# One weight block of 124 is fetched as 120 rows and 8 rows

### What is the reference?

```python
n = rms_norm(h, g_mix)
z = n @ w_in                       # q, k, v, conv b, c, h, two gates
y_attn = sliding_window_sink_attention(q, k, v, sinks) @ w_attn_o
y_conv = gated_short_conv(ch, cb, cc, conv_w) @ w_conv_o
h = h + (sigmoid(ga) * y_attn + sigmoid(gc) * y_conv) @ w_out
h = h + memory_cross_attention(rms_norm(h, g_xattn), mem_n, w_xq, w_xkv, w_xo)
gu = rms_norm(h, g_ffn) @ w_gate_up          # 2048 x 11264
h = h + (silu(gu[:, :5632]) * gu[:, 5632:]) @ w_down
out = rms_norm(h, g_final)
```

### What was edited?

The block that begins at slot 200 (of 0, 2, ..., 246) is fetched by two transfers instead of one: rows 0 to 119 count on the block's usual semaphore, rows 120 to 127 on one of their own, for which TensorE also waits. The 120 rows go to 15 DMA engines with 8 rows each, the 8 rows to 8 engines with one row each; a usual block gives each of the 16 engines 8 rows. All other blocks and all work on the data stay as they are.

```diff
+UNEVEN = 200
...
+        s_rest = sem("last_rows_of_uneven_block_loaded")
...
+                if n == UNEVEN:
+                    rows = ring[:, n % RING:n % RING + PER, :].rearrange("p a w -> p (a w)")
+                    sp.dma_start(rows[0:120, :], stored(n)[0:120, :]).then_inc(s_loaded[n % RING // PER], 16)
+                    sp.dma_start(rows[120:P, :], stored(n)[120:P, :]).then_inc(s_rest, 16)
+                    continue
                 sp.dma_start(ring[:, n % RING:n % RING + PER, :].rearrange("p a w -> p (a w)"), stored(n)
                              ).then_inc(s_loaded[n % RING // PER], 16)
...
             def narrow(n, tiles, width, left, bk):
 
                 pe.wait_ge(*loaded(n))
+                if n == UNEVEN:
+                    pe.wait_ge(s_rest, 16)
```

### What does the profiler show before the change?

How to read it: one execution, slowest core, us unless ns; L and a number is a source line. 1 busy time by engine, 2 the same in 40 slices (tenths; PEclk the granted TensorE clock), 3 DMA queues, 4 the chain that set the end, 5 groups by cost and what they waited for, 6 DMA issues and landing times.

```text
span 805.1 us, 6788 instructions; the slowest of 8 cores (800.7 to 805.1 us)
## 1 busy us (share of the span) xinstructions
PE 628.7 (78%) x2662; PEld 257.9 (32%) x2662; DVE 88.6 (11%) x195; ACT 70.0 (9%) x134; POOL 0.2 (0%) x4
## 2 busy tenths in 40 slices
PE   3799888767879999997897766867666678687777
PEld 1343233223228853533432222212222243222223
DVE  1203000302006640102100000000000001000001
ACT  2003010202013310103110000000000000000000
POOL 0000000000000000000000000000000000000000
PEclk9999998998777888889797898899999989878787
DMA  9999999999999999999999999999999999999991
GB/s 273 328 334 331 330 331 339 334 339 342 336 340 337 341 335 341 337 336 341 337 340 340 339 337 339 339 339 338 341 339 337 341 339 339 339 341 341 341 324 67
DMA packets 19858, 264.95 MB, mean 329 GB/s; under 512 B 2290, under 2 KB 2930, under 8 KB 3572
## 3 DMA queue, kind: packets, MB, share of 16 engines
q1 hardware_dynamic: 19392, 263.99, 97.0%
q10 hardware_dynamic: 436, 0.53, 0.2%
HBM read 263.99 MB, written 0.52 MB: 329 GB/s over the span
## 4 chain that ended last, share of the span: by engine, by line
DMA 65%; PE 32%; issue 1%; ACT 1%; DVE 1%; SPq 0%; DVEq 0%; ACTq 0%
DMA ring<-weights 65%; PE bank L385 11%; PE bank L578 6%; PE bank L410 5%; PE bank L397 2%; PE bank L448 2%; PE bank L462 2%; PE bank L443 1%; PE bank L468 1%; PE bank L561 1%; PE bank L655 0%; PE bank L544 0%; PE bank L717 0%; SPq L346 0%; ACT L860 0%
## 5 line engine op out<-in xcount | busy, mean ns | idle before, releaser
L410 PE MATMUL bank<-ring,x_t 128*64 128x512 f32 (+1 forms) x960 | 229.0, 628 | 95.5 <-DMA ring<-weights 88.6
L410 PEld LDWEIGHTS bank<-ring,x_t 128*64 128x64 f32 x960 | 84.7, 154 | 231.3 <-issue 227.1
L385 PE MATMUL bank<-ring,hid_t 128*64 128x512 f32 x344 | 97.7, 720 | 29.1 <-DMA ring<-weights 28.8
L385 PE MATMUL bank<-ring,x_t 128*64 128x512 f32 x256 | 70.8, 704 | 24.4 <-DMA ring<-weights 24.3
L385 PEld LDWEIGHTS bank<-ring,hid_t 128*64 128x64 f32 x344 | 31.4, 159 | 94.4 <-issue 94.3
L385 PEld LDWEIGHTS bank<-ring,x_t 128*64 128x64 f32 x256 | 23.1, 157 | 70.3 <-issue 70.2
L462 PE MATMUL bank<-ring,x_t 128*64 128x512 f32 x128 | 29.2, 598 | 3.3 <-DMA ring<-weights 3.2
L578 PE MATMUL bank<-w_hi,mem_hi 128*128 128x512 f32 x64 | 29.8, 465 | 1.7 <-DVE w_lo L1037 1.7
L385 PE MATMUL bank<-ring,merged_t 128*64 128x512 f32 x112 | 28.2, 668 | 0.4 <-ACT merged_t L736 0.4
L578 PE MATMUL bank<-w_hi,mem_lo 128*128 128x512 f32 x64 | 28.3, 442 | 0.0
L578 PE MATMUL bank<-w_lo,mem_hi 128*128 128x512 f32 x64 | 28.1, 439 | 0.0
(11 more groups left out here) (186 smaller groups left out, 279.7 us busy)
## 6 DMA issues: line engine op xcount, KB each, us to landing
ring<-weights SPq DMA_DIRECT2D x123, 2048.0 KB, 44.9
mem_rows<-mem_rows SPq DMA_DIRECT2D x2, 1024.0 KB, 43.5
x_halo<-x_halo SPq DMA_DIRECT2D x1, 1024.0 KB, 15.5
ring<-weights SPq DMA_DIRECT2D x1, 1024.0 KB, 39.0
h<-x_own SPq DMA_DIRECT2D x1, 512.0 KB, 5.9
ring<-weights SPq DMA_DIRECT2D x1, 512.0 KB, 39.9
ring<-weights SPq DMA_DIRECT2D x2, 256.0 KB, 37.4
out_folded<-y SPq DMA_DIRECT2D x1, 256.0 KB, 2.2
```

The costliest lines, as they stand in the source:

```text
L385: mm = nc.tensor.matmul(banks[c][half * T:half * T + T, :], left, slot(n)[:, col:col + BANK], start=first, stop=last)
L410: mm = nc.tensor.matmul(bk[half * T:half * T + T, 0:width], left(k), slot(n)[:, col:col + width], start=k == 0, stop=k == KT - 1)
```

### How long did it take before?

| what | value |
|---|---|
| median of 3 runs | 805.68 us (803.2 to 806.97) |
| the profiled execution | 806.65 us |
| its span, slowest core | 805.1 us (cores 800.7 to 805.1) |
| TensorE busy | 628.7 us, 78% |
| VectorE, ScalarE busy | 88.6 us, 70.0 us |
| DMA queue of SyncE | 19392 packets, 263.99 MB, 97.0% of 16 engines' span |
| HBM read | 263.99 MB, 329 GB/s over the span |
| a block, from issue to landing | 44.9 us (median of 123) |

### What happened to the run time?

New time over old: 1.009, so slower.

The kernel became slower: 812.53 us (median of 6 runs, 810.89 to 815.05) against 806.33 us for the kernel before in the same set of runs, a ratio of 1.009 (95% interval 1.0074 to 1.0106), which is 7.3 us (6.0 to 8.5); the two medians themselves lie 6.2 us apart. The profiled execution took 813.44 us, its slowest core 811.9 us, the others 804.3 to 810.2 us.

The account below looks back on a forecast made before the run. The weight stream was taken to bound the kernel: sparing the late engine takes up to 4 less 0.8, about 3 us, off the slowest core's 805.1 us, other cores then standing at about 802; forecast 803.0 us, within 800.0 to 807.0.

Parts of the forecast that it names:

- That the weight stream sets the end: Around the change DMA engines are always busy at 339 GB/s, TensorE 69 of 100 us; last blocks' delivery sets the end.
- That bytes and rates stay as they are: Across the split block, bytes stay the same; each engine keeps 21 GB/s, 0.77 us per 16 KB row, 6.2 us per 8.
- That the second transfer itself is free: At the block of slot 200, the second transfer's issue is hidden behind a queue of 45 us.
- That up to 3 us come back, if the late engine is the spared one: At the stream's end, sparing the late engine takes up to 4 less 0.8, about 3 us, off the slowest core.
- the late engine: At the stream's end, one DMA engine of 16 drags some 4 us behind the next ones; no row numbers it.
- engines 7 and 15 are usually slower: Skill's rule on DMA engines: the split would spare 15; a late engine 7 would get a row more.
- The way to the slower side: The late engine is one of eight with nine rows; the end moves by 0.77 us to 806.4; over 0.5% slower: 0.07.

### Why was the prediction wrong?

The main cause: fetching one block by transfers of fewer than all 128 rows slowed every DMA engine of the core while the block was carried out. On core 1 the rate fell from 344 to 193 GB/s between 640 and 650 us, packets of 16 KB took 1.39 us in place of 0.77, and from 630 to 660 us about 7.8 us of stream were lost, with all engines busy. The data of slots 242 and 243 arrived 7.6 us later, the span grew by 6.8 us, and the time by 0.9%.

- *That the weight stream sets the end* was right. The delay at slot 200 came through to the end nearly whole, 145 us later, since nothing in the stream had slack.
- *That bytes and rates stay as they are, so that a row costs an engine 0.77 us and eight rows 6.2 us whoever carries them* is the step that failed. The sum took the rate of 339 GB/s, 21 for each engine, as untouched by the split, with no row for it; the term that it lacked is the slower rate, 7.3 us in the time. That needs neither the unequal shares over 15 and 8 engines nor the ninth row that eight engines get: with 64 and 64 rows, equal over 16 engines, the cost was 8.4 us (6.5 to 10.3), with the 120 rows alone, the last eight left out, 8.2 us (5.8 to 10.5). Both were measured against runs of the kernel before at 792.7 us.
- *That the second transfer itself is free* was right within the noise: the block in two transfers of all 128 rows and half the columns each cost 0.7 us (-0.4 to 1.9).
- *That up to 3 us come back, if the late engine is the spared one*, is nowhere seen. The 120 rows alone spare one engine its 128 KB and give no other a row more, and yet they cost as much as the equal split; the two intervals are too wide to exclude a gain of 2 us. On core 1 one engine was still alone for about 5 us at the end of the stream, 25 to 28 GB/s from 798 to 803 us; before, from 789 to 794 us, it was 20 to 25 but for 1 us at 49. Which number the late engine has was not found. So the rule that the prediction quoted from the Trainium skill, "DMA: Bandwidth & Descriptors", section "Latency and other measured facts", that engines 7 and 15 are usually slower, is neither borne out nor refuted here. The same row of the Trainium skill gives as its best guess a cause that holds only for transfers issued from GpSimd, and SyncE issues these; the prediction left that out.
- *The way to the slower side* that was named, 0.77 us for a ninth row, was nearly ten times too small, and the range ended at 807.0 us. A time slower by over 0.5%, which came, had been given a chance of 0.07.

What makes the engines slow is narrowed down, not recorded. With the split into 120 and 8 rows kept and the block's rows stored 17,024 bytes apart in HBM in place of 16,384, the cost stayed (9.4 us, 7.4 to 11.3). A usual transfer of 128 rows that reads rows 34,048 bytes apart cost nothing (-0.3 us, -1.4 to 0.9). What the costly runs have in common, and the free ones lack, is that the block comes in transfers of fewer than 128 rows. The likely consequence, which no record shows row by row, is that the rows are dealt to the engines in another way, so that an engine writes to other partitions (the on-chip memory's 128 rows) than in its usual blocks. It would then also read other rows, and the runs do not separate the two. All eight cores fetched the block so at about the same time; whether one core alone would pay the cost was not tried.

Half of the block's bytes split by rows cost half, 4.3 us (2.6 to 5.9), so the cost goes with the bytes split by rows. In that run packets of other blocks can be told by their size, and all 60 that began in the slow 10 us took 1.05 us or more, 1.23 us on average in place of 0.77. This fits engines that meet where they write on the chip and hold each other up, those with usual blocks too; that they meet there is argued, not shown. The Trainium skill, "DMA: Bandwidth & Descriptors", section "The descriptor swizzle", says that in a transfer of 128 partitions each engine writes through one port of the on-chip memory; the free split by columns and the costly split by rows are in line with that, but no record here tells which engine writes where. By the Trainium skill, "SBUF — State Buffer", section "Door 1: The DMA port swizzle", with 4 ports for 16 partitions at 27.2 GB/s each, eight transfers of 16 rows would run at an estimated 109 GB/s; the run had 188 GB/s in its slowest 10 us and cost 7.7 us, no more than two halves, so the measurement speaks against that simple count for a deep queue. A likely reason, not tested: engines that are several us apart in the stream do not work on the same small transfer at one time. In the free split by columns the block's packets of 8 KB began over 11.3 us, where its 2 MB need 6.2 us at 339 GB/s.

### What carries over to other kernels?

In a stream that keeps all DMA engines busy, as here, split a transfer by columns, not by rows: two transfers of all 128 rows cost 0.7 us or nothing, two of 64 rows 8.4 us for a 2 MB block. Before moving load from one engine to others, ask whether the new transfers still cover all 128 rows, and price them by the rate, not by the count of rows alone. A DMA share of 1.00 does not say that the stream runs at its rate: at 1.04 it moved 193 GB/s here, so read the GB/s beside the share.

### What did the runs show of the hardware that was not expected?

- Packets of all engines slow down together. Around one block of 2 MB that is split by rows the core's rate falls to about 200 GB/s for 10 us and more, on all eight cores (177 to 221 GB/s between 640 and 650 us), while the busy share stays near 1.00.
- The cost hardly depends on the kind of split by rows: 120 rows alone 8.2 us, 64 and 64 rows 8.4 us, eight times 16 rows 7.7 us, all with intervals that overlap.
- Right after the slow stretch the engines are faster than usual: all eight cores moved 410 to 434 GB/s for 4 us (core 1 from 660 to 664 us: 422, with packets of 16 KB at 0.63 us) in place of 339. So 339 GB/s is not the most that they can move. On core 1 it brought little back, as 326 GB/s followed from 670 to 680 us.
- A lone engine at the end of the stream ran at 25 GB/s, little over the 21 GB/s of one among sixteen; at that rate its 128 KB of one block take an estimated 5 us.
